# All engines' calls up to the fourth feed-forward step written out in a new interleaved order; VectorE alone subtracts the first norm's means

### What does this kernel compute?

```python
def layer_norm(x, g, b):
    mu = mean(x); var = mean(square(x - mu))
    return (x - mu) * rsqrt(var + LN_EPS) * g + b

def hybrid_mixer(x, ...):
    z = x @ w_in + b_in
    q, k, v, xl, gl = split(z)                       # 5 x 512 columns
    y_attn = chunk_band_attention(q, k, v, rel_table)  # 8 heads, own chunk of 64 and 8 before
    xl = causal_dwconv(xl, lconv_w, lconv_b)         # width 4
    y_lru = rg_lru(xl, w_a, b_a, w_x, b_x, lam) * gelu(gl)
    return concatenate([y_attn, y_lru]) @ w_out + b_out

def conv_gated_ffn(x, ...):
    u = causal_dwconv(x @ w_up + b_up, fconv_w, fconv_b)   # 1024 -> 2 x 2816, width 3
    val, gate = split(u)
    return (gelu(gate) * val) @ w_down + b_down

def reference(x, ...):
    h = layer_norm(x, ln_in_g, ln_in_b)
    h = layer_norm(ALPHA * h + hybrid_mixer(h), ln1_g, ln1_b)
    return layer_norm(ALPHA * h + conv_gated_ffn(h), ln2_g, ln2_b)
```

### What does the change do?

Every engine's list is written out call by call up to the fourth feed-forward step, with the calls of neighbouring stages interleaved differently (first transposes and recurrence products, attention units, output products, first norm). Rows 2 to 4 of the input are loaded ahead of weight block 2. VectorE alone subtracts the first norm's means, each just ahead of its use, and computes the variance first, still in two instructions. TensorE opens four up products (weights 0, 1, 3, 4) beside the norm's column tiles in place of two. What is computed stays the same, and the loop from the fourth step on stays as it was.

```diff
...
-POOL_MEANS = (3, 4, 5, 6, 7)
...
+UP_OF = {0: 0, 1: 1, 3: 2, 4: 3}
+LOOP_FROM = 4
...
             sp.dma_start(cols[:, :], io["cols"]).then_inc(consts_in, 16)
-            for t in TILE_OF_BLOCK[0]:
-                load_x(t)
+            load_x(0)
+            load_x(1)
             sp.dma_start(ident[:, :], io["ident"]).then_inc(ident_in, 16)
             load_job(0)
             load_job(1)
-            load_x(TILE_OF_BLOCK[1][0])
+            load_x(2)
+            load_x(3)
+            load_x(4)
             load_job(2)
-            load_x(TILE_OF_BLOCK[1][1])
             load_job(3)
-            load_x(TILE_OF_BLOCK[1][2])
-            load_job(JOB_GATES)
-            for t in TILE_OF_BLOCK[2][:2]:
-                load_x(t)
+            load_x(5)
+            load_x(6)
+            load_job(4)
...
+            norm_of(0)
+            norm_of(1)
+            weights_lo(0)
+            norm_of(2)
+            xl_head(0)
+            xl_head(1)
+            weights_lo(2)
+            xl_tail(0)
+            norm_of(3)
+            xl_tail(1)
...
-            def take_mean(k):
-
-                pool.wait_ge(mean_ready, 1)
-                pool.wait_ge(squared, k + 1)
-                g.tensor_tensor(out=zT[k], in0=zT[k], in1=mean_b, op=ALU.subtract).then_inc(mean_off, 1)
-
-            for k in POOL_MEANS:
-                take_mean(k)
...
+            def mean_out():
+
+                act.wait_ge(sum_done, 1)
+                nc.scalar.activation(mean_b, bank(MIX_SUM)[:, 0:Q], ACT.Copy).then_inc(mean_ready, 1)
+                nc.scalar.activation(mean_square, bank(MIX_SUM)[:, 0:Q], ACT.Square).then_inc(mean_squared, 1)
+
+            def deviate():
+
+                act.wait_ge(var_b_done, 2)
+                nc.scalar.activation(var_b, var_b, ACT.Sqrt).then_inc(deviation, 1)
...
+            square(7)
+            mean_out()
+            deviate()
+            h1_high(0)
+            h1_high(1)
+            h1_whole(0)
+            h1_high(2)
+            h1_whole(1)
+            h1_high(3)
+            h1_high(4)
+            weights_hi(34)
+            h1_high(5)
+            h1_whole(2)
...
-            for k in range(POOL_MEANS[0]):
-                take_mean(k)
-            dve.wait_ge(squares_done, 1)
-            dve.wait_ge(mean_squared, 1)
-            own.did(v.tensor_tensor(out=var_b, in0=bank(MIX_SQUARES)[:, 0:Q], in1=mean_square, op=ALU.subtract))
-            own.wait()
-            v.tensor_scalar(var_b, var_b, 0.0, EPS, ALU.max, ALU.add).then_inc(var_b_done, 1)
-            dve.wait_ge(deviation, 1)
-            v.reciprocal(rstd_b, var_b).then_inc(rstd_b_done, 1)
-            dve.wait_ge(rstd_b_done, 1)
-            scale1(0)
-            for k in range(KD):
-                if k + 1 < KD:
-                    scale1(k + 1)
-                h1_low(k)
-            weights_lo(JOB_FFN + 5)
+            def variance():
...
                 dve.wait_ge(squared, k + 1)
-                v.tensor_tensor(out=zT[k], in0=zT[k], in1=mean_b, op=ALU.subtract).then_inc(mean_off_dve, 1)
+                v.tensor_tensor(out=zT[k], in0=zT[k], in1=mean_b, op=ALU.subtract).then_inc(mean_off, 1)
 
             def scale1(k):
 
-                if k in POOL_MEANS:
-                    dve.wait_ge(mean_off, POOL_MEANS.index(k) + 1)
-                else:
-                    dve.wait_ge(mean_off_dve, k + 1)
+                dve.wait_ge(mean_off, k + 1)
+                dve.wait_ge(rstd_b_done, 1)
                 v.scalar_tensor_tensor(zT[k], zT[k], col("g1", k), rstd_b, ALU.mult, ALU.mult
...
+            def variance():
+
+                dve.wait_ge(squares_done, 1)
+                dve.wait_ge(mean_squared, 1)
+                v.scalar_tensor_tensor(var_b, bank(MIX_SQUARES)[:, 0:Q], EPS, mean_square, ALU.add, ALU.subtract
+                                       ).then_inc(var_b_done, 1)
+                dve.wait_ge(var_b_done, 1)
+                v.tensor_scalar(var_b, var_b, EPS, None, ALU.max).then_inc(var_b_done, 1)
+
+            def invert_deviation():
+
+                dve.wait_ge(deviation, 1)
+                v.reciprocal(rstd_b, var_b).then_inc(rstd_b_done, 1)
 
...
+            add_res(7)
+            weights_lo(33)
+            variance()
+            take_mean(0)
+            invert_deviation()
+            scale1(0)
+            take_mean(1)
+            take_mean(2)
+            scale1(1)
+            h1_low(0)
+            take_mean(3)
+            scale1(2)
+            h1_low(1)
+            take_mean(4)
+            scale1(3)
+            scale1(4)
+            take_mean(5)
+            h1_low(2)
+            take_mean(6)
+            scale1(5)
+            h1_low(3)
+            take_mean(7)
+            scale1(6)
+            h1_low(4)
+            scale1(7)
+            h1_low(5)
+            weights_lo(34)
+            h1_low(6)
+            h1_low(7)
+            weights_lo(35)
...
-            def first_up():
-
-                for f in range(2):
+            def first_high(f, k):
+                n = UP_OF[f]
+                w_hi, w_lo = (a[f][:, :].rearrange("p (k n) -> p k n", k=KD)[:, k, :] for a in (ffn_hi, ffn_lo))
+                if k == 0:
                     wait_low(pe, JOB_FFN + f)
-                for k in range(KD):
-                    w = [[a[f][:, :].rearrange("p (k n) -> p k n", k=KD)[:, k, :] for a in (ffn_hi, ffn_lo)]
-                         for f in range(2)]
-                    pe.wait_ge(h1_hi, k + 1)
-                    for f in range(2):
-                        nc.tensor.matmul(bank(f)[:, 0:Q], w[f][0], h1T_hi[:, k, :], start=k == 0, stop=False)
-                        nc.tensor.matmul(bank(f)[:, 0:Q], w[f][1], h1T_hi[:, k, :], start=False, stop=False)
-                    pe.wait_ge(h1_lo, k + 1)
-                    for f in range(2):
-                        last = nc.tensor.matmul(bank(f)[:, 0:Q], w[f][0], h1T_lo[:, k, :], start=False,
-                                                stop=k == KD - 1)
-                        if k == KD - 1:
-                            last.then_inc(up_done, 1)
+                pe.wait_ge(h1_hi, k + 1)
+                nc.tensor.matmul(bank(n)[:, 0:Q], w_hi, h1T_hi[:, k, :], start=k == 0, stop=False)
+                nc.tensor.matmul(bank(n)[:, 0:Q], w_lo, h1T_hi[:, k, :], start=False, stop=False)
+
+            def first_low(f, k):
+                w_hi = ffn_hi[f][:, :].rearrange("p (k n) -> p k n", k=KD)[:, k, :]
+                pe.wait_ge(h1_lo, k + 1)
+                last = nc.tensor.matmul(bank(UP_OF[f])[:, 0:Q], w_hi, h1T_lo[:, k, :], start=False, stop=k == KD - 1)
+                if k == KD - 1:
+                    last.then_inc(up_done, 1)
 
             def down_ready(t):
                 wait_low(pe, JOB_FFN + 3 * t + 2)
@@ -2120,22 +2395,295 @@
...
+            turn(0, 6)
+            turn(0, 7)
+            xl_product(0)
+            xl_product(1)
+            xl_product(2)
+            turn(1, 0)
+            turn(1, 1)
+            xl_product(3)
+            turn(1, 2)
+            turn(1, 3)
+            gates(0)
+            turn(1, 4)
+            turn(1, 5)
+            gates(1)
+            turn(1, 6)
+            turn(1, 7)
+            xl_product(4)
+            turn(2, 0)
...
-            for u in range(ATT_STEPS + 1):
-                if u < NU:
-                    scores(u)
-                if (now := attend_at(u)) is not None:
-                    attend(*now)
-                for step in MIX_BESIDE.get(u, ()):
-                    mix(*step)
-                if 0 <= u - TURN_LAG < NU:
-                    turn_probs(u - TURN_LAG)
...
+            scores(0)
+            scores(1)
+            scores(2)
+            turn_probs(0)
+            scores(3)
+            turn_probs(1)
+            scores(4)
+            scores(5)
+            turn_probs(2)
+            scores(6)
+            turn_probs(3)
+            attend(0, 0)
+            scores(7)
+            turn_probs(4)
+            scores(8)
+            attend(0, 1)
+            turn_probs(5)
+            scores(9)
+            attend(1, 0)
+            turn_probs(6)
...
+            mix(6, 4, 8)
+            mix(7, 4, 8)
+            sum_early()
+            sum_late()
+            squares_early()
+            squares_late()
+            first_high(0, 0)
+            first_high(4, 0)
+            first_high(1, 0)
+            first_high(3, 0)
+            first_low(1, 0)
+            first_low(4, 0)
+            first_high(0, 1)
+            first_low(0, 0)
+            first_high(1, 1)
+            first_high(4, 1)
+            first_high(3, 1)
...
```

More of the change, by code:

```diff
@@ L790, in tables @@
[L790 to L801, removed]
@@ new lines, in _ @@
+            input_u(0)
+            input_u(1)
+            input_u(2)
+            norm_of(9)
+            norm_of(10)
+            xl_head(7)
+            norm_of(11)
+            xc_low(5)
+            xl_tail(7)
+            norm_of(12)
+            xl_head(8)
+            input_u(3)
```

(404 more changed lines are left out.)

1366 lines of the change are left out of this document (713 added, 653 removed).

### What does the profiler show before the change?

How to read it: one execution, slowest core, us unless ns; L and a number is a source line. 1 busy time by engine, 2 the same in 40 slices (tenths; PEclk the granted TensorE clock), 3 DMA queues, 4 the chain that set the end, 5 groups by cost and what they waited for, 6 DMA issues and landing times.

```text
span 545.9 us, 8703 instructions; the slowest of 8 cores (540.7 to 545.9 us)
## 1 busy us (share of the span) xinstructions
PE 500.3 (92%) x3179; PEld 458.5 (84%) x3179; DVE 416.9 (76%) x710; ACT 332.2 (61%) x529; POOL 189.8 (35%) x312
## 2 busy tenths in 40 slices
PE   1869999999999999999888896799999999999994
PEld 1859988898888898888788895799999999999983
DVE  6988899889886968412677755698998888788756
ACT  3778999997768566112676744665555655555520
POOL 3541666758742603701664323122112220000003
PEclk9987999999999999999899999799999999999998
DMA  8553150000013266200121151545666666555302
GB/s 228 190 169 118 38 194 1 2 1 1 1 39 108 77 192 167 107 1 10 40 78 38 41 192 39 203 155 197 204 218 196 210 211 194 177 181 186 116 0 77
DMA packets 17932, 62.68 MB, mean 115 GB/s; under 512 B 2129, under 2 KB 2657, under 8 KB 17890
## 3 DMA queue, kind: packets, MB, share of 16 engines
q1 hardware_dynamic: 17890, 62.13, 36.1%
HBM read 61.08 MB, written 1.05 MB: 114 GB/s over the span
## 4 chain that ended last, share of the span: by engine, by line
PE 66%; DVE 15%; ACT 9%; issue 4%; POOL 3%; DMA 1%; DVEq 0%; SPq 0%; ACTq 0%; POOLq 0%
PE pair L204 20%; PE pair L205 20%; PE pair L206 20%; PE pair L1981 2%; PE pair L1991 1%; DMA z<-in_x 1%; ACT hT_hi L914 1%; DVE pair L1292 1%; DVE ffn_lo L1244 1%; ACT probs L1132 1%; PE pair L1787 1%; DVE wo_lo L1244 1%; DVE probsT_lo L1614 1%; ACT z L971 1%; DVE hT_lo L1278 1%
## 5 line engine op out<-in xcount | busy, mean ns | idle before, releaser
L204 PE MATMUL pair<-h1T_hi,ffn_hi 128*128 128x258 f32 x336 | 95.3, 284 | 0.0
L205 PE MATMUL pair<-h1T_lo,ffn_hi 128*128 128x258 f32 x336 | 94.9, 283 | 0.0
L206 PE MATMUL pair<-h1T_hi,ffn_lo 128*128 128x258 f32 x336 | 94.8, 282 | 0.0
L1244 DVE TENSOR_TENSOR ffn_lo<-raw,ffn_hi 128x1024 fp32r<-128x1024 f32 x66 | 80.5, 1219 | 10.1 <-ACT ffn_hi L905 10.1
L878 POOL TENSOR_SCALAR up<-up,cols 128x2 f32<-128x2 f32 x44 | 24.9, 566 | 159.3 <-ACT up L1215 158.9
L905 ACT ACTIVATE ffn_hi<-raw 128x1024 fp32r<-128x1024 f32 x66 | 69.7, 1055 | 15.9 <-DMA raw<-in_weights 15.4
L205 PEld LDWEIGHTS pair<-h1T_lo,ffn_hi 128*128 128x128 f32 x336 | 63.7, 189 | 0.8
L204 PEld LDWEIGHTS pair<-h1T_hi,ffn_hi 128*128 128x128 f32 x336 | 63.4, 189 | 0.8
L206 PEld LDWEIGHTS pair<-h1T_hi,ffn_lo 128*128 128x128 f32 x336 | 63.4, 189 | 0.0
L204 PE MATMUL pair<-hT_hi,wxl_hi 128*128 128x384 f32 (+2 forms) x160 | 58.6, 366 | 1.4 <-DVE wxl_lo L1244 1.0
L205 PE MATMUL pair<-hT_lo,wxl_hi 128*128 128x384 f32 (+2 forms) x160 | 57.2, 357 | 0.0
(11 more groups left out here) (238 smaller groups left out, 1388.4 us busy)
## 6 DMA issues: line engine op xcount, KB each, us to landing
raw<-in_weights SPq DMA_DIRECT2D x95, 512.0 KB, 3.6
z<-in_x SPq DMA_DIRECT2D x16, 512.0 KB, 7.3
near_a<-in_near SPq DMA_DIRECT2D x1, 512.0 KB, 5.8
b_down<-in_ffn_b_down SPq DMA_DIRECT2D x1, 512.0 KB, 6.4
gain<-in_ln_g SPq DMA_DIRECT2D x1, 512.0 KB, 7.6
shift<-in_ln_b SPq DMA_DIRECT2D x1, 512.0 KB, 8.4
out<-res SPq DMA_DIRECT2D x2, 256.0 KB, 2.2
near_b<-in_near SPq DMA_DIRECT2D x1, 384.0 KB, 5.0
```

Of the source, the lines that this page charges most:

```text
L204: pe.matmul(out, w_hi, x_hi, start=start, stop=False)
L205: pe.matmul(out, w_hi, x_lo, start=False, stop=False)
L206: return pe.matmul(out, w_lo, x_hi, start=False, stop=stop)
L1244: step = v.tensor_tensor(out=lo, in0=src, in1=f32(hi), op=ALU.subtract)
```

### What were the times without the change?

| | |
|---|---|
| time before, median of 3 runs | 548.32 us |
| the profiled execution's own time, and its span | 547.66 us, 545.9 us |
| spans of the cores | 540.7 to 545.9 us |
| PE busy, share of the span | 500.3 us, 92% |
| DVE, ACT, POOL busy | 416.9 us (76%), 332.2 us (61%), 189.8 us (35%) |
| PE's share of the chain that ended last | 66% |
| DMA, mean share of 16 engines on its main queue | 36.1% |
| PE busy in 0 to 20 us, 20 to 60 us, 60 to 260 us | 7.99, 33.17, 197.48 us |
| PE busy in 260 to 340 us, 340 to 400 us | 69.42, 54.64 us |
| PE busy in 400 to 500 us, 500 to 546 us | 100.00, 37.63 us |
| low part of a feed-forward weight block on DVE (L1244) | 1,219 ns each |

### What happened to the run time?

Slower: a run takes 1.6% more time than it did.

| | |
|---|---|
| changed kernel, 7 executions | median 556.15 us (553.92 to 568.67) |
| kernel before, 7 executions in the same set | 545.94, 547.91, 548.32, and four at 559.53 to 561.93 us |
| ratio of the compared executions | 1.0157, 95% interval 1.0117 to 1.0198 |
| the profiled execution of the changed kernel | 553.92 us, span 552.1 us |
| the unaltered changed kernel again, in a later set (7 executions) | median 540.93 us; ratio 0.9869, 0.9843 to 0.9895 |

By the ratios the changed kernel is 1.6% slower in the first set and 1.3% faster in the second.

A forecast was written before the change was run, and what follows sets the result against it. TensorE was taken to bound the kernel, busy 500.3 of 545.9 us, with only its waits to win. Gains of 1.8 + 3 + 2.5 = 7.3 us, less about 0.5 us, gave 6.8 us: 541.5 us, range 533 to 550.

The forecast's parts named there:

- what restarts cost: From 20 to 60 us, PE restarts slowly after each wait, at granted clock 0.87; mixing transposes and products wins back about 1 us.
- the sum: Whole kernel: 1.8 + 3 + 2.5 = 7.3 us gained, less about 0.5 us for new small waits: 6.8 us.
- The strongest way to a slower result: High or low parts reach PE later: attention waits doubled, block 2 late by 4 us, about 560 us; over 2% slower: 0.05.
- First norm: First residual norm: variance ahead of the means, 2.0 us on DVE, shortens PE's 6.2 us wait; 1.8 us gained.
- Recurrence, 20 to 60 us: PE loses 6.8 us there; mixing transposes and products wins about 2 us of waits and 1 us of clock.
- Attention and mixing: From 260 to 340 us PE loses 10.6 us; later units' scores and output products put between hide about 2.5 us.

### Why was the prediction wrong?

**The outcome's main cause is the granted clock.** The prediction was 541.5 us, and the measured median 556.15 us. In every one of the seven executions behind it, one to three pairs of neighbouring cores had a mean clock of only 0.88 to 0.93, where the others had about 0.98, and the time is that of the slowest core. The trace of one of them shows what lies behind the mean: a stretch of 160 us at a granted clock of 0.81, which I call a cut. One cut costs its cores about 16 us: in one execution of the changed kernel cores 6 and 7 took 549.8 and 551.4 us, and the six others 532.5 to 539.1 us with the same instructions. The time, set by the slowest core, goes up by some 13 us, from 538.44 to 540.93 us without a cut to 552.93 to 553.33 us with one. With all weights zero, which leaves the instructions as they are and changes only the numbers that they work on, no execution had a cut; the changed kernel then took 540.38 us (4 executions) and the kernel before 545.87 us (10 executions).
**The step that failed** is the one left out. I took the clock to stay at full speed wherever PE does not wait, and counted only what restarts cost; the runs showed 0.81 for 160 us on pairs whose PE was 99 to 100% busy, worth 13 us or more of the time, where the sum had nothing. The kernel before had given the sign: of the three executions behind its 548.32 us one took 561.02 us. The strongest way to a slower result was sought in new waits of 4 us and more, with 560 us as its time. The time it gave is near the measured one, but by luck, as the mechanism is another: no new wait of PE behind the first tile was longer than 2.8 us on any core.

**The sum was near in size, in part by luck, and in a later set the forecast held.** There the unaltered changed kernel had a median of 540.93 us and a ratio of 0.9869 (0.9843 to 0.9895), because 4 of its 7 executions had no cut. So the forecast of 6.8 us stands for the order alone: 5.5 us with zero weights, 7.2 us by that ratio (0.0131 x 547 us). The luck is that two of its three terms were off in opposite directions.

**The terms of the sum.** Cores without a cut, before against after, as medians:

- First norm: 1.8 us forecast. PE's wait for the first high part fell from 6.2 to 4.3 us, so 1.9 us. From the last matmul of the output projection to the first up product it took 8.4 us before and 6.9 us after, so 1.5 us. In the traces the variance begins 0.04 us after the last sum is there, where 2.0 us of means stood ahead of it before. With the norm and the first feed-forward steps alone changed, the whole kernel gained 0.2%.
- Recurrence, 20 to 60 us: 3 us forecast, nothing kept. There the waits of PE did fall, from 7.3 to 5.0 us in all, and the clock rose from 0.91 to 0.96 and above. But in the first 20 us they grew from 12.1 to 13.0 us, and from 60 to 260 us from 3.1 to 4.9 us, most of it a new wait of 2.7 us for a low part written by POOL. The last value product began at 251 us in both kernels.
- Attention and mixing: 2.5 us forecast, 6.7 us measured (81.9 us before and 75.2 us after, from the last value product to the last output product). This is most of the gain. PE waited 10.0 us there on core 0 before, most of it for low parts of the probabilities, and 3.2 us on an uncut core after. Core 0 of the kernel before, waits of PE from 250 to 340 us:

```profile
PE pair L1991 <- DVE probsT_lo L1614: 5.7, 6, 1.5
PE pair L2054 <- DVE ln L1647: 1.3, 1, 1.3
PE pair L204 <- DVE probsT_lo L1614: 1.2, 1, 1.2
PE pair L1972 <- ACT probs L1132: 1.2, 1, 1.2
```

Core 3 of the changed kernel in its repeated run, from 250 to 330 us:

```profile
PE pair L2272 <- POOL probs L715: 1.4, 1, 1.4
PE pair L2253 <- ACT probs L1070: 1.0, 2, 0.6
PE pair L2257 <- POOL near_lo L709: 0.4, 1, 0.4
PE pair L2272 <- DVE probsT_lo L1667: 0.4, 1, 0.4
```

The waits of the turned probabilities (L1991 before, L2272 after) fell from 5.7 to 1.8 us, as scores of later units and pieces of the output projection now stand between the turns.

**Whether the change itself makes the cuts likelier** is shown on one chip and open in general. The kernel before has them too: in 7 of 18, 2 of 17 and 5 of 17 executions on three chips. In the set behind the 556.15 us the changed kernel had one in 7 of 7 executions, and by its times the kernel before in 4 of 7, which is too few to tell. On the second of the three chips the new recurrence order had one in 10 of 15 executions with real weights there, always on cores 6 and 7 and in both traces of that chip that show it from 45 to 205 us; the old order had 4 of 29, on differing pairs. With zero weights ahead of the feed-forward steps it had 0 of 6, and with zero weights in them 7 of 8, so on that chip the cuts come from the part ahead of the feed-forward steps, not from the new norm. On the first of the three, the changed part up to the norm alone had 2 of 5, against 11 of 29 with the old one, which shows no difference. In the first profile one pair was also cut from 340 us, after the norm, so that place exists too. One reason for the early ones would be the closed gap: in the ten microseconds ahead of 45 us core 7 has waits in the old order and runs at 0.56 to 0.76 of the clock, and in the new one at 1.00. It can't be the whole reason, as core 0 of a cut execution passes as many matmuls there at 1.00 and is not cut. With one pause of 3.5 us put back at 40 us, cuts were no more frequent than in the kernel before (3 of 13 against 5 of 17), but on a third chip, where the changed kernel did not run without the pause. That reason is therefore argued, not shown.

### What carries over to other kernels?

On a kernel that keeps all eight cores' TensorE 92% busy, the granted clock can take more than a new order gives: a forecast for such a change needs a branch in which a pair of cores loses it, priced from runs (here 13 us of the time for one stretch, about twice the gain). Read the span and mean clock of every core before reading a single wait; the cores at full clock tell what the order is worth, and zero operands with the same instructions measure it. Where every execution of one kernel is cut, a ratio to the uncut executions of the other says nothing of the order. In a list of in-order engines, what is won early (2.3 us of waits between 20 and 60 us here) is only kept if the stages around it do not wait for something else.

### What did the hardware show?

- The cuts that were traced look alike: 0.81 for about 160 us (45 to 205 us, three traces) or 163 us (340 to 503.6 us, one trace). They end while PE is still fully busy, and come to both cores of a pair within a microsecond.
- Two executions of the changed kernel took 568 us, with one pair at a mean clock of 0.88 and the others near 0.98. Two cuts of 160 us one after the other would give 0.87 (an estimate from 0.98 less 0.19 x 320 / 567); no trace shows them.
- A granted clock of 0.81 costs less than a fifth of the pace: 635 matmuls in 100 us in place of 699 in the feed-forward steps, 9% fewer. With a cut from 45 to 205 us the last value product began at 265.3 and 268.4 us on cores 6 and 7, and at 249.6 to 254.6 us on the six others.
- On two of the chips some executions were hit far harder, also of the kernel before (580 to 595 us, with four, six or all eight cores at mean clocks of 0.81 to 0.93).
